# The first two pairs of v and the first three of up multiplied in plain f32 on raw weights

## The edit

The four chunks of v's first two pairs and the six of up's first three no longer pass through the rings. They are loaded into buffers of their own, in space that is unused at that time, those of up once the attention's last values are done. TensorE multiplies the raw f32 weights with f32 activations (`whole`); for v these are x times gain, not yet normalised, and VectorE multiplies the sums by the norm's factor as it moves them. VectorE folds the squares of x before TensorE sums them. The order of the splits, the hold on them through out, the place of some loads and of the previous block's norm are set anew; the rest of the change is indexing. v's other two pairs and up's other thirteen stay split, as does every other stage.

```diff
@@ -70,7 +70,7 @@
-NORM_1 = (3, 4)
+NORM_1 = (4, 5)
...
@@ -87,35 +87,53 @@
-RAW, RING, AHEAD = 8, 8, 7
+RAW, RING = 8, 8
+WHOLE_PAIRS = (*range(FIRST["v"], FIRST["v"] + 2), *range(FIRST["oa"], FIRST["oa"] + 0), *range(FIRST["up"], FIRST["up"] + 3))
+WHOLE = [c for c, (p, _) in enumerate(CHUNKS) if p in WHOLE_PAIRS]
+SPLIT = [c for c, (p, _) in enumerate(CHUNKS) if p not in WHOLE_PAIRS]
+NSPLIT = len(SPLIT)
+def split_upto(c):
+    return sum(n <= c for n in SPLIT)
+def lows_upto(p):
+    return sum(n <= p for n in range(NPAIR) if n not in WHOLE_PAIRS)
...
-    return min(NCHUNK, c + 1 + AHEAD, 6 + 2 * c)
-HOLD = (LAST_CHUNK[FIRST["out"]], LAST_CHUNK[FIRST["up"] - 1])
+    return min(NSPLIT, split_upto(c) + RING, c + 3 if c < 4 else 2 * c)
+HOLD = (FIRST["out"] * 2, 2 * FIRST["up"] - 1)
...
-    by = split_by(c) if c < 1 else split_by(c) - 1
+    by = split_by(c) - (c >= 0)
...
-    if c >= first:
-        by = min(by, split_by(first - 1) - 1 + 2 * max(0, c - last))
-    return NCHUNK if c >= NCHUNK - AHEAD else by
+    if first <= c <= last:
+        by = min(by, split_by(first - 1) - 1 + (c - first) // 2)
+    elif c > last:
+        by = min(by, split_by(first - 1) - 1 + (last - first) // 2 + 2 * (c - last))
+    return NSPLIT if split_upto(c) >= NSPLIT - RING + 1 else by
...
-    return LAST_CHUNK[FIRST["kv"]] < c <= LAST_CHUNK[FIRST["ob"]] and c % 16 == 3
+    return c in SPLIT and LAST_CHUNK[FIRST["kv"]] < c <= LAST_CHUNK[FIRST["ob"]] and c % 16 == 3
...
-    return c + 1 - by_vector, by_vector
+    return split_upto(c) - by_vector, by_vector
...
@@ -215,6 +233,13 @@
+        whole_at = {c: r_ff + (4 + n) * 4 * KH * CW for n, c in enumerate(n for n in WHOLE if STAGE_OF[CHUNKS[n][0]] == "v")}
+        whole_at.update({c: r_ff + (2 + n) * 4 * KH * CW for n, c in enumerate(n for n in WHOLE if STAGE_OF[CHUNKS[n][0]] == "up")})
+        whole_at.update(dict(zip((n for n in WHOLE if STAGE_OF[CHUNKS[n][0]] == "oa"), (r_v, r_sq, r_mixing + 8 * KH * P + 8))))
+        whole_w = {c: place(f"whole{c}", [P, KH, CW], F32, o) for c, o in whole_at.items()}
+        x_n = place("x_n", [P, KT, TT], F32, r_sq)
+        x2_g = place("x2_g", [P, KT, TT], F32, r_b)
...
@@ -341,21 +368,27 @@
-                if c >= RAW:
-                    sp.wait_ge(lo_ready, c - RAW + 1)
-                sp.dma_start(raw[:, c % RAW], weights[c]).then_inc(w_in[c % RAW], 16)
+                if c in WHOLE:
+                    if STAGE_OF[CHUNKS[c][0]] == "up":
+                        sp.wait_ge(valued, NG)
+                    sp.dma_start(whole_w[c][:, :, :], weights[c]).then_inc(whole_in[c], 16)
+                    return
+                m = SPLIT.index(c)
+                if m >= RAW:
+                    sp.wait_ge(lo_ready, m - RAW + 1)
+                sp.dma_start(raw[:, m % RAW], weights[c]).then_inc(w_in[m % RAW], 16)
...
                 load(c)
-                if c == 2:
+                if c == 5:
                     sp.dma_start(xp[:, :, :], x_prev).then_inc(xp_in, 16)
-                if c == 5:
+                if c == 10:
                     sp.dma_start(mask_col[:, :], prev_mask.to_broadcast([P, 1])).then_inc(small_in, 16)
                     sp.dma_start(nsink[:, :], sinks.to_broadcast([P, H])).then_inc(small_in, 16)
-                if c == 12:
+                if c == 18:
                     sp.dma_start(mix_w[:, :, :], sgu_t).then_inc(mix_w_in, 16)
...
@@ -404,17 +437,17 @@
-            for c in range(3):
-                high(c)
...
-                copy(x_cat[:, ks, 0, :], x_g[:, ks, :]).then_inc(x_hi, 1)
-            for c in range(3, split_by(-1)):
-                high(c)
+                copy(x_cat[:, ks, 0, :], x_n[:, ks, :]).then_inc(x_hi, 1)
+            for m in range(split_by(-1)):
+                high(m)
...
+                if p in WHOLE_PAIRS:
+                    return
...
@@ -525,7 +558,10 @@
-                        copy(x2_cat[:, k, 0, :], x2[:, k, :], gain_s[:, G2, k:k + 1]).then_inc(x2_hi, 1)
+                        last = copy(x2_g[:, k, :], x2[:, k, :], gain_s[:, G2, k:k + 1])
+                    last.then_inc(x2_g_ready, 1)
+                    act.wait_ge(x2_g_ready, j + 1)
+                    copy(x2_cat[:, tiles(p), 0, :], x2_g[:, tiles(p), :]).then_inc(x2_hi, 1)
...
@@ -614,40 +651,51 @@
                 tt(x_g[:, ks, :], x[:, ks, :], gain_s[:, G1, ks].unsqueeze(2).to_broadcast([P, KH, TT]), ALU.mult).then_inc(x_gained, 1)
-            rest(0)
+                dve.wait_ge(x_squared, half + 1)
+                k = half * KH
+                tt(x_sq[:, k:k + 2, :], x_sq[:, k:k + 2, :], x_sq[:, k + 2:k + 4, :], ALU.add).then_inc(x_folded, 1)
             variance(0, B_STAT)
-            rest(1)
             dve.wait_ge(spread_done, 1)
...
                 ks = slice(2 * n, 2 * n + 2)
-                tt(x_g[:, ks, :], x_g[:, ks, :], spread_of(B_STAT).unsqueeze(1).to_broadcast([P, 2, TT]), ALU.mult).then_inc(x_g_ready, 1)
+                tt(x_n[:, ks, :], x_g[:, ks, :], spread_of(B_STAT).unsqueeze(1).to_broadcast([P, 2, TT]), ALU.mult).then_inc(x_g_ready, 1)
...
                 dve.wait_ge(x_hi, n + 1)
-                tt(x_cat[:, ks, 1, :], x_g[:, ks, :], x_cat[:, ks, 0, :].bitcast(F32), ALU.subtract).then_inc(x_split, 1)
+                tt(x_cat[:, ks, 1, :], x_n[:, ks, :], x_cat[:, ks, 0, :].bitcast(F32), ALU.subtract).then_inc(x_split, 1)
...
             x_low(1)
+            keep_spread(0, B_STAT, W_SCALE)
             normed(3)
...
             to_16(x_16[:, KH:KT, :], x_cat[:, KH:KT, 0, :]).then_inc(x_16_ready, 1)
-            for c in range(2, low_by(-1)):
-                rest(c)
+            for m in range(low_by(-1)):
+                rest(m)
...
                 stage, j = STAGE_OF[p], p - FIRST[STAGE_OF[p]]
-                dve.wait_ge(low_out, p + 1)
                 if stage == "up" and j >= TMP:
                     dve.wait_ge(relu_ready, j - TMP + 1)
+                if p in WHOLE_PAIRS:
+                    dve.wait_ge(chunk_used, LAST_CHUNK[p] + 1)
+                    sums_ = ps[:, slot(p):slot(p) + 2, 0:TT]
+                    if stage == "v":
+                        dve.wait_ge(rstd_b_ready, 1)
+                        tt(dest(p), sums_, rstd_b[:, :].unsqueeze(1).to_broadcast([P, 2, TT]), ALU.mult).then_inc(added, 1)
+                    else:
+                        ts(dest(p), sums_, X_SCALE if stage == "oa" else W_SCALE, None, ALU.mult).then_inc(added, 1)
+                    return
+                dve.wait_ge(low_out, lows_upto(p))
                 highs_ = ps[:, slot(p):slot(p) + 2, 0:TT]
...
@@ -829,14 +875,16 @@
-                if p in AWAITED:
+                if p in AWAITED and STAGE_OF[p] != "out":
...
-                if c == 3:
+                if c == 5:
...
-                if p is not None and p not in AWAITED:
+                if p is not None and p not in AWAITED and STAGE_OF[p] != "out":
...
+                if c > 0 and pair_end(c - 1) is not None and STAGE_OF[pair_end(c - 1)] == "out":
+                    finish(pair_end(c - 1))
...
@@ -892,6 +940,7 @@
+            wait_added(pool, FIRST["v"])
...
@@ -1019,20 +1068,22 @@
-                    pe.wait_ge(lo_ready, c + 1)
+                    ring = SPLIT.index(c) % RING
+                    pe.wait_ge(lo_ready, split_upto(c))
...
@@ -1139,10 +1191,36 @@
+            def first_split(p):
+                stage = STAGE_OF[p]
+                return p == next(n for n in range(FIRST[stage], NPAIR) if n not in WHOLE_PAIRS)
+            def whole(c):
+                p, half = CHUNKS[c]
+                stage = STAGE_OF[p]
+                source = {"v": x_g, "oa": u, "up": x2_g}[stage]
+                pe.wait_ge(whole_in[c], 16)
+                for i in range(KH):
+                    k = half * KH + i
+                    if stage == "v" and i == 0:
+                        pe.wait_ge(x_gained, half + 1)
+                    if stage == "oa" and i == 0:
+                        pe.wait_ge(a_ready, 1)
+                    if stage == "up" and k % 2 == 0 and p == FIRST[stage]:
+                        pe.wait_ge(x2_g_ready, k // 2 + 1)
+                    for j in range(2):
+                        last = mm(ps[:, slot(p) + j, 0:TT], whole_w[c][:, i, j * P:(j + 1) * P], source[:, k, :],
+                                  start=(k == 0), stop=(k == KT - 1))
+                    if c == 0 and i == 0:
+                        spread(0, B_STAT)
+                last.then_inc(chunk_used, 1)
             def operand_ready(p, k):
                 stage = STAGE_OF[p]
-                if p != FIRST[stage]:
+                if not first_split(p):
                     return
...
@@ -1179,9 +1257,8 @@
             for half in range(2):
-                pe.wait_ge(x_squared, half + 1)
-                sums(0, x_sq, B_STAT, range(half * KH, (half + 1) * KH), KT - 1)
-            spread(0, B_STAT)
+                pe.wait_ge(x_folded, half + 1)
+                sums(0, x_sq, B_STAT, (half * KH, half * KH + 1), KH + 1)
```

(52 more changed lines are left out.)

## The program it belongs to

```python
def in_proj(x, ln1_g, w_in):
    xn = rmsnorm(x, ln1_g)
    h = xn @ w_in
    u, v, q, k, va, ga, gb = jnp.split(h, IN_OFFSETS, axis=-1)
    u = jax.nn.gelu(u)
    v = jax.nn.gelu(v)
...
# a = u * (tril(W_s) @ RMSNorm(v) + b): causal mixing in chunks of 128 positions, 8 groups
# b = sliding-window attention: 16 query heads, 4 key heads, window 128, ALiBi, a sink per head
def merge_and_ffn(x, a, b, ga, gb, w_oa, w_ob, w_out, ln2_g, w_up, w_down):
    h = jax.nn.sigmoid(ga) * (a @ w_oa) + jax.nn.sigmoid(gb) * (b @ w_ob)
    x = x + h @ w_out
    xn = rmsnorm(x, ln2_g)
    return x + jnp.square(jax.nn.relu(xn @ w_up)) @ w_down
# the outputs are rmsnorm(x, lnf_g), the new keys and values, and the normalised v row of the sample
```

## The kernel as it stood

| what | before |
|---|---|
| time, median of 3 | 283.49 us (283.44 to 294.74) |
| the profiled execution, its own time | 283.12 us |
| its span on the slowest core (3) | 281.4 us (cores: 274.0 to 281.4) |
| granted clock of core 3, mean | 0.905 |
| TensorE busy | 256.7 us, 91% |
| VectorE busy | 234.4 us, 83% |
| ScalarE busy | 204.5 us, 73% |
| GpSimd busy | 62.4 us, 22% |
| HBM | 73.07 MB moved, 260 GB/s mean |

### Profiler output for the unedited kernel

The page is one execution under the profiler, slowest core; times in us unless marked ns, Lnnn a source line. Parts: engine busy times, 40 slices in busy tenths (PEclk is TensorE's granted clock), DMA queues, the critical chain, the costliest instruction groups (busy, mean ns, idle before and its releaser), DMA issues.

```text
span 281.4 us, 6273 instructions; the slowest of 8 cores (274.0 to 281.4 us)
## 1 busy us (share of the span) xinstructions
PE 256.7 (91%) x2434; PEld 241.6 (86%) x2434; DVE 234.4 (83%) x358; ACT 204.5 (73%) x331; POOL 62.4 (22%) x81
## 2 busy tenths in 40 slices
PE   3278999999999999799999997999999999999972
PEld 3268999899897988589999986999999999999971
DVE  1379969779997999864999969999999999989912
ACT  4468675685999999954856786767998969676600
POOL 3220080091005300012400020021442222053511
PEclk9999988999889999957988997998888899889997
DMA  6989999997878477993877673999999998999202
GB/s 174 308 293 277 327 300 290 317 334 197 294 225 307 181 240 245 294 293 103 280 264 217 230 274 97 299 321 348 335 328 319 291 336 276 293 339 358 108 0 76
DMA packets 21389, 73.07 MB, mean 260 GB/s; under 512 B 3024, under 2 KB 3408, under 8 KB 21360
## 3 DMA queue, kind: packets, MB, share of 16 engines
q1 hardware_dynamic: 21216, 72.66, 79.2%
q10 hardware_dynamic: 144, 0.02, 0.0%
HBM read 71.86 MB, written 1.06 MB: 259 GB/s over the span
## 4 chain that ended last, share of the span: by engine, by line
PE 78%; DVE 9%; issue 4%; ACT 3%; DMA 3%; POOL 1%; SPq 0%; POOLq 0%; DVEq 0%; ACTq 0%
PE ps L1202 44%; PE ps L1209 21%; DVE w_lo L582 5%; DMA raw<-weights 3%; PE ps L998 2%; PE ps L1096 2%; ACT w_hi L385 1%; PE ps L1078 1%; ACT x_cat L385 1%; PE ps L1025 1%; PE ps L1026 1%; PE ps L1029 1%; PE ps L1068 1%; PE ps L1037 1%; POOL rstd L889 1%
## 5 line engine op out<-in xcount | busy, mean ns | idle before, releaser
L582 DVE SCALAR_TENSOR_TENSOR w_lo<-raw,w_hi 128x1024 f16<-128x1024 f32 x132 | 165.9, 1279 | 6.7 <-ACT w_hi L385 6.3
L385 ACT ACTIVATE w_hi<-raw 128x1024 fp32r<-128x1024 f32 x129 | 133.5, 1050 | 21.3 <-DMA raw<-weights 20.9
L1202 PE MATMUL ps<-x_cat,w_hi 128*128 128x260 f32 x608 | 98.7, 309 | 2.7 <-DVE x_cat L630 1.5
L1202 PEld LDWEIGHTS ps<-x_cat,w_hi 128*128 128x128 f32 x608 | 84.4, 207 | 5.0 <-issue 3.2
L1209 PE MATMUL ps<-x,w_lo 128*128 128x130 f16 x608 | 52.0, 233 | 1.9 <-DVE w_lo L582 1.9
L1209 PEld LDWEIGHTS ps<-x,w_lo 128*128 128x128 f16 x608 | 37.9, 103 | 5.7 <-DVE w_lo L582 2.1
L385 ACT ACTIVATE low_sums<-ps 128x260 f32<-128x260 f32 x54 | 20.1, 373 | 30.3 <-PE ps L1209 30.3
L1202 PE MATMUL ps<-r_cat,w_hi 128*128 128x260 f32 x256 | 40.0, 301 | 0.0
L1202 PEld LDWEIGHTS ps<-r_cat,w_hi 128*128 128x128 f32 x256 | 34.1, 199 | 0.0
L919 POOL TENSOR_TENSOR r_cat<-relu,r_cat 128x260 fp32r<-128x260 f32 x16 | 15.1, 948 | 35.7 <-ACT r_cat L385 35.6
L1209 PE MATMUL ps<-r,w_lo 128*128 128x130 f16 x256 | 21.1, 227 | 0.0
(11 more groups left out here) (184 smaller groups left out, 305.9 us busy)
## 6 DMA issues: line engine op xcount, KB each, us to landing
raw<-weights SPq DMA_DIRECT2D x132, 512.0 KB, 6.6
x<-x_own SPq DMA_DIRECT2D x2, 260.0 KB, 3.3
y_out<-y SPq DMA_DIRECT2D x2, 260.0 KB, 2.1
xp<-x_prev SPq DMA_DIRECT2D x1, 512.0 KB, 11.6
mix_w<-sgu_t SPq DMA_DIRECT2D x1, 512.0 KB, 8.1
mix_b<-sgu_b SPq DMA_DIRECT2D x1, 512.0 KB, 12.1
kv_out<-kv SPq DMA_DIRECT2D x1, 260.0 KB, 6.0
kt_dec<-cache_kt SPq DMA_DIRECT2D x1, 128.0 KB, 4.8
```

Of the source, the lines that this page charges most:

```text
L385: return nc.scalar.activation(dst, src, ACT.Copy, scale=scale)
L582: stt(out=w_lo[:, c % RING], in0=raw[:, c % RAW], scalar=W_SCALE, in1=w_hi[:, c % RING].bitcast(F32), op0=ALU.mult, op1=ALU.subtract).then ...
L1202: mm(ps[:, slot(p) + j, 0:2 * TT], w_hi[:, c % RING, i, j * P:(j + 1) * P], x_[:, k, :, :].rearrange("p a t -> p (a t)"), start=(k == 0), ...
```

## A guess before measuring

TensorE was taken to bound the kernel nearly everywhere (91% busy). Gains of 7.0 us at the start and 2.4 us at up make 9.4 us, less about 2 us for the clock: 276.0 us, between 271.5 and 281.0.

## Timing with the edit

The kernel now needs 1.9% more time.

The change makes the kernel slower: 288.1 us (median of five runs, 287.46 to 290.21) against 283.49 us (five runs, 280.83 to 294.74). The ratio is 1.019, with a 95% interval of 1.012 to 1.026, so it is clear that the kernel is slower and open whether it is so by over 2%. The profiled execution took 288.06 us, the span of its slowest core is 286.3 us.

The account below looks back on a forecast made before the run.

Parts of the forecast that it names:

- A plain chunk costs 1.70 us at full clock, 0.2 us more than a split one: In v and up: eight plain f32 products take TensorE 1.70 us at full clock, a split chunk 1.48 us.
- The fifth chunk starts at 19.0 us instead of 26.0: At the start, in v: four plain chunks begin at 10.0 us, so the fifth chunk's products start 7.0 us earlier.
- The transfers catch up behind it, and the 7.0 us are kept: After v: transfers lose their lead, but products of the previous block's keys and values let them catch up; 7.0 us gained.
- The stall of 1.90 us before up and the slow clock behind it go, 2.4 us net: Where out turns into up: 1.9 us stall and about 1.7 us slow clock go, six chunks cost 0.2 us more each.
- I take back about 2 us for the clock: Granted clock: its fall to 0.82 after dense work should come earlier without the pause before up, costing about 2 us.
- The named way to no gain: Over the middle: denser TensorE work lowers the clock 3%, transfers stall kv and q; about 284 us, no separate chance given.

Follow-up runs that it names:

- the first three experiments: Changed kernel with only up plain (293.3 us), with only v plain (287.88 us), and with ScalarE's lead cut (282.98 us), all on one chip.
- the last three experiments: Changed kernel with plain products by zeros (282.95 us), with only v's first pair plain (278.59 us), and with lead cut plus zeros (274.43 us), on another chip.

## Review

### Why the prediction was wrong

I forecast 276.0 us, from a sum of 9.4 us gained and 2 us given back to the clock. The kernel took 288.1 us, outside the range and on the other side.

**The main cause is TensorE's granted clock.** On some pairs of cores, in every run, it is held at 0.81 from about 20 us to about 180 us of a span of 286 us. In the profiled run the two held cores averaged 285.0 us, the others 276.5 us, and the slowest core is the time. Plain f32 products bring it on, as its place shows. With only v's chunks plain the hold came from 20 to 180 us again, and the kernel took 287.88 us; with only up's, it began at about 175 us instead, eleven microseconds after up's first plain product, and the kernel took 293.3 us; v is split there as before, so nothing starts early. On the chip of these two kernels, and of one with less lead for ScalarE, all 24 runs with plain products had held cores, and four of the 13 of the kernel before. So plain products are not needed for a hold, but with them it came every time.

What it is in them that does this is not settled. With the same instructions and waits but zeros in those products no core was held, and the kernel took 282.95 us, level with the kernel before (ratio 0.998). But this ran on a second chip, where the kernel before never had a held core in 13 runs and the changed kernel was not run with real activations; so the chip may be the reason as well as the zeros.

**The second cause is ScalarE's lead, and it took the gain from the cores that were not held.** ScalarE prepares weights ahead of TensorE. With that lead cut at two places, the unheld cores averaged 268.3 us instead of 276.5, and the kernel took 282.98 us, set by its held cores. With the lead cut and zeros as well it took 274.43 us, 8.3 us below the 282.7 us of the kernel before on the same chip; zeros alone had brought it to 282.95 us. The two causes don't add up: without the first alone and without the second alone the time is about 283 us each, because the slowest core goes by whichever is left.

Step by step:

- *A plain chunk costs 1.70 us at full clock, 0.2 us more than a split one.* A little low. I took it from products that filled 1.84 us "at a clock of about 0.9"; the clock was in fact 1.00 there (core 3, 60 to 64 us). Measured at 1.00, six plain chunks fill 10.8 us (155.23 to 166.02 us on core 4 of the kernel with the lead cut), 1.80 us each, so 0.3 us more than the 1.48 us of a split one.
- *The fifth chunk starts at 19.0 us instead of 26.0.* Early, but the gain is smaller than 7.0 us. It starts at 20.4 us on core 4 and at 19.8 us on average over the cores. The 26.0 us was the latest of the eight cores before; their average was 24.4 us.
- *The transfers catch up behind it, and the 7.0 us are kept.* This step failed. The next stage's first product (the previous block's keys) started at 33.3 us on core 4, against 33.8 us on core 3 before, and over all cores no earlier than before (33.4 and 33.1 us on average). The forecast looked at when TensorE would need each transfer, and not at ScalarE, which by the sixth chunk goes for a weight eight chunks ahead before it takes out sums that TensorE's next operands hang on. TensorE waited for ScalarE (2.8 us on core 4), and ScalarE for a transfer that TensorE did not need yet. Before, ScalarE reached about as far ahead, but TensorE was later: between 22 and 32 us it waited 0.2 us for transfers (core 3).
- *The stall of 1.90 us before up and the slow clock behind it go, 2.4 us net.* This failed for the same reason: the wait became 3.8 to 5.5 us on the unheld cores, with half clock behind it. Up's six raw chunks stand in the same queue in front of the weights that ScalarE splits during out. With the lead cut there, up's plain products start without a wait.
- *I take back about 2 us for the clock.* This is the step that put the time on the wrong side. I had counted on the falls of the kernel before, 10 to 35 us long, coming earlier, and had them begin after ten microseconds of dense work; the row read for it shows only that the clock was low from 190 us, some 17 us after up began at 172.33 us (from 185 to 190 us it was still 1.00). What came was one hold of 160 us, worth 8.5 us between held and unheld cores of one execution, and 11.6 us with the lead cut. The named way to no gain (clock lower by 3% over the middle, the kv and q stages stalled, 284 us) was right in kind and too small in size: from 35 to 180 us the held cores are at 0.79 to 0.81, and cores 0, 3 and 4 were at 0.89 to 0.95 before.

The Trainium skill, "TensorE: Matmul & The Clock Gate", in Part 1 under "Seeing it yourself", tells of a peak-current limiter that takes the clock to 13/16 (0.8125) once three cores of a die run dense matmuls, and says that it depends on the data and that all-zero operands don't trip it. The 0.81 of all the held stretches agrees; the runs with zeros fit, with the doubt about the chip. It also says that the whole die is taken and that the level is held while the load lasts. Here cores 4 and 5 were held while 6 and 7 of the same die ran at 0.97, and core 4 was let go near 180 us and ran at 1.00 from 188 to 280 us with TensorE busy for 89.8 of those 92 us; the measurements decide.

### What to carry to other kernels

Count a plain f32 product not only by its cycles but by what it may do to the clock: read the granted clock of every core, in stretches, before trusting any gain on TensorE, since the slowest core sets the time and one held pair is enough. With two plain chunks in place of ten the kernel took 278.59 us, 1% less than the kernel before on the same chip; with four, on another chip, it took 287.88 us, 1.9% more than the kernel before there. Compare such runs on one chip: the kernel before had held cores in four of 13 runs on the one and in none of 13 on the other. Take the start of a stage from all cores, not from the slowest alone. And when a stage starts earlier, look at each in-order engine that works ahead for it: what it prepares for later must not stand in its list before what the next product waits for.

### What the runs showed of the hardware

- The hold at 0.81 comes to pairs of neighbouring cores, not to dies, and the pairs differ from run to run. On the chip of the first three experiments the kernel before had it too in four of 13 runs (in one of them cores 2 and 3 at 0.87 to 0.88 and 286.4 us; the other cores about 0.97). The changed kernel had it in all five of its runs, with the lead cut in all twelve, with only v plain and with only up plain in all six each. On the chip of the last three experiments no run had it: with zeros (14 runs), with one plain pair (four), and the kernel before (13).
- Where a trace has it, its length hardly depends on what runs: from about 20 to about 180 us in three kernels, with split products alone in most of that time. After a start at 175 us it lasted to the end, over 100 us. In one run of the kernel before (294.25 us, without a trace), cores 6 and 7 had a mean clock of 0.81 over their whole span and took 289.5 and 292.5 us, so it can last longer still. What sets this length, and why some pairs are spared, I have not found.
- In the profiled runs of the three kernels with holds from 20 us, and of the one with only up plain, no unheld core has a fall to 0.81 of its own, where in the kernel before all eight have one of about 30 us between 190 and 225 us. With zeros, on the second chip, cores 6 and 7 still have it.
- Zeros in the plain products also make later activations zero in part (half of v, 3 of 16 pairs of up). The stages right after v's plain products (kv and q) don't read them, and core 0 was at 0.97 from 35 to 180 us, so what was zeroed later can hardly explain the missing hold there; for up's share it can.
